# Joining stage: the residual times alpha is added by VectorE on the way out of PSUM, not by a diagonal matmul on TensorE

## The chip, the cores and the metric

One Trainium2 chip, one core. The metric is the device time of one execution in microseconds (us), lower is better. Everything is computed in float32.

## What is computed

One inference step of a two-layer decoder trunk for 1024 prompt rows and 32 sample rows, D_MODEL = 1024. Layer 0 mixes tokens with a gated convolution and a linear recurrence, layer 1 with a Conformer convolution and latent attention. Each layer ends with a mixture of experts (16 experts, 2 for each token) and a LayerNorm over the sum of residual and expert outputs:

```
ALPHA = (2 * DEPTH) ** 0.25
...
xp = layer_norm(ALPHA * xp + mp, ln_mix_g[l], ln_mix_b[l])
...
xp = layer_norm(ALPHA * xp + moe(xp, w_router, b_router, w_exp_in[l], w_exp_out[l]), ln_ffn_g[l], ln_ffn_b[l])
...
def moe(x, ...):
    ...
    y_assign = yb[dest].reshape(n_tok, TOP_K, -1)
    return jnp.einsum('tk,tkd->td', gate.astype(x.dtype), y_assign).reshape(shape)
```

The step that matters here is the last one of a layer: for each token, ALPHA times its residual plus gate 1 times the row of its first expert plus gate 2 times the row of its second, and the LayerNorm of that.

## The kernel before, in words

The kernel is one program with a hand-written instruction stream for each engine. Semaphores order the engines. The stages follow one another: mixer of layer 0, its output projection with LayerNorm (`*_mix`), routing (`*_route`), experts (`*_experts`), the join (`*_ffn`), and the same for layer 1. The join of layer 1 ends the kernel.

The tokens are cut into NT = 9 tiles of P = 128 rows (the last holds the 32 sample rows). The experts leave their output rows in DRAM (`yb`), the mixers' stage has left the residual rows there (`xm`). The join runs over t = 0 to 8, with three buffers of each kind (t % 3) and two pairs of PSUM banks (t % 2):

- **GpSimd** (`pool_ffn`, L915) gathers the two expert rows of every token of tile t into `y1` and `y2` (in the tile `wo`), two indirect DMAs a tile. From t = 3 on it waits for `f_sum` of tile t-3, that is until TensorE has read the buffers.
- **SyncE** (`sp_ffn`) loads the residual of tile t+3 into `xres` (in `xrn`, L900) once `f_sum` of tile t is there, and then stores the finished tile t (L902) after `n_ln`. `xres` of tiles 0 to 2 is loaded before the stage, in `sp_experts`.
- **ScalarE** (`act_ffn`) makes two diagonal matrices of gates for each tile (L955, L956) and once in a layer `alphas`, the identity times ALPHA (L950). It computes the square root for the LayerNorm (L569), and in layer 0 it copies the transposed tile into `xT` (L962).
- **TensorE** (`pe_ffn`) adds in PSUM (`add_up`): `alphas` times the residual (L929, two matmuls of 128x512), then the two diagonal matrices times the gathered rows (L933, four matmuls). The profile shows every such matmul as two rows. The first part waits for the residual, for the diagonals (`f_diag`) and for the pair of banks to be free, which is `f_free` of tile t-2; the second part for the gather (`f_g`). In layer 0, `turn(t - 1)` follows `add_up(t)`: it waits for the normalized tile t-1 (`n_ln`) and transposes it (L491, 8 matmuls) for layer 1. In layer 1 there is no `turn`.
- **VectorE** (`dve_ffn`) waits for `f_sum` and reads the sum from PSUM twice: statistics of the two halves (L981) and their aggregation (L982), then the subtraction of the mean times the gain (L989), which raises `f_free`. After ScalarE's root come the reciprocal (L992) and the last multiply-add (L994), which raises `n_ln`.

The mixers' stage (`dve_mix`) does its own residual addition on VectorE already: L601 multiplies the residual by ALPHA and adds the projection from PSUM, and L587, L589, L610, L612 and L613 are its LayerNorm, reading SBUF. `mul_add` is a helper for a `scalar_tensor_tensor` instruction (L255 in the profile).

```
def mul_add(out, x, scalar, acc):
    return nc.vector.scalar_tensor_tensor(out, x, scalar, acc, ALU.mult, ALU.add)
```

Of the kernel before, what the change touches and what calls it, by code (L numbers as in the profile page):

```python
# [18 lines left out]
ACT = mybir.ActivationFunctionType  # L19
AX = mybir.AxisListType  # L20

P = 128
D = 1024
# [8 lines left out]
ALPHA = 4.0 ** 0.25  # L32
# [51 lines left out]
def build(nc, io):  # L84
    ctx = contextlib.ExitStack()
    with ctx:
        sems = {}

        def sem(name):
            if name not in sems:  # L90
                sems[name] = ctx.enter_context(nc.semaphore(name))
            return sems[name]

        def keep(name, shape, dt=F32):
            return ctx.enter_context(nc.sbuf_tensor(name, shape, dt))

        def phase(stack):
            return lambda name, shape, dt=F32: stack.enter_context(nc.sbuf_tensor(name, shape, dt))

        PS = ctx.enter_context(nc.psum_tensor("PS", [P, 8, 512], F32))  # L100
# [5 lines left out]
        ident, ones, tri = cst[:, C_ID:C_ID + P], cst[:, C_ONE:C_ONE + P], cst[:, C_TRI:C_TRI + P]  # L106
# [6 lines left out]
        stat = keep("stat", [P, 2, 6])  # L113
        mv = keep("mv", [P, 2])
# [4 lines left out]
        lng, lnb = lngb[:, 0, :], lngb[:, 1, :]  # L119
# [85 lines left out]
        with contextlib.ExitStack() as st:  # L205
            sb = phase(st)
            yst = sb("yst", [P, 3, KD, P])
            xrn = sb("xrn", [P, 6, D])
            xres, xn = xrn[:, 0:3, :], xrn[:, 3:6, :]
            sx = sb("sx", [P, D])  # L210
            xts = sb("xts", [P, KD, P])
            lgp = yst[:, 0, 0, :]
            rt = [sb(f"rt{n}", [P, NT, EXPERTS]) for n in range(9)]
            rs = [sb(f"rs{n}", [P, NT, 4]) for n in range(6)]
            rk = [sb(f"rk{n}", [P, NT, 1]) for n in range(5)]
            cum = sb("cum", [P, NT + 1, EXPERTS])
            cnt = [sb(f"cnt{n}", [P, EXPERTS]) for n in range(4)]
            cnti = sb("cnti", [P, EXPERTS], I32)

            destf, hif, lof = (sb(n, [P, 2 * NT]) for n in ("destf", "hif", "lof"))  # L220
            hii = sb("hii", [P, 2 * NT], I32)
            table = sb("table", [P, NB], I32)
            ohl = wo[:, 0:3, :].rearrange("p a b -> p (a b)")[:, 0:2 * NT * P].rearrange("p (q c) -> p q c", c=P)
            ohh = wo[:, 3:5, :].rearrange("p a b -> p (a b)")[:, 0:2 * NT * NB].rearrange("p (q c) -> p q c", c=NB)


            w2s = sb("w2", [P, 2, F_EXP // P, D])
            w1 = [xT[:, :, 0:2 * F_EXP], yT[:, :, 0:2 * F_EXP], wo]
            w2 = [w2s[:, 0, :, :], w2s[:, 1, :, :], xrn[:, 0:4, :]]
            y1, y2 = wo[:, 0:3, :], wo[:, 3:6, :]  # L230
            ex1, ex2 = (yst[:, n, :, :].rearrange("p a b -> p (a b)") for n in (1, 2))
            gx = [ex1[:, 256 * n:256 * (n + 1)] for n in range(2)]
            xtb = ex1[:, 512:768].rearrange("p (k t) -> p k t", t=GR)
            idx2 = sb("idx2", [P, 2], I32)
            ex0 = yst[:, 0, :, :].rearrange("p a b -> p (a b)")
            dg = ex0[:, 0:6 * P].rearrange("p (s k c) -> p s k c", s=3, k=2)
            alphas = ex0[:, 6 * P:7 * P]
            sg, hb = ex2[:, 0:P], ex2[:, P:2 * P]
            ht = ex2[:, 2 * P:3 * P].rearrange("p (k t) -> p k t", t=GR)
            ysb = ex2[:, 3 * P:7 * P].rearrange("p (a c) -> p a c", a=2)  # L240
# [13 lines left out]
        def mul_add(out, x, scalar, acc):  # L254
            return nc.vector.scalar_tensor_tensor(out, x, scalar, acc, ALU.mult, ALU.add)  # L255
# [639 lines left out]
        def sp_ffn(sp, l):  # L895
            out = io["x1"] if l == 0 else io["y"]
            for t in range(NT):
                if t + 3 < NT:
                    sp.wait_ge(sem("f_sum"), 9 * l + t + 1)
                    sp.dma_start(xres[:, t % 3, :], xm[l][(t + 3) * P:(t + 4) * P, :]).then_inc(sem(f"n_in_x{t % 3}"), 16)  # L900
                sp.wait_ge(sem("n_ln"), 18 * l + 9 + t + 1)
                sp.dma_start(out[t * P:(t + 1) * P, :], xn[:, t % 3, :]).then_inc(sem(f"n_out{t % 3}"), 16)  # L902
            for s in range(3):
                sp.wait_ge(sem(f"n_out{s}"), 16 + 96 * l + 96)
# [14 lines left out]
        def pe_ffn(pe, l):  # L919

            def add_up(t):
                s = t % 3
                pe.wait_ge(sem(f"n_in_x{s}"), 96 * l + 48 + t // 3 * 16 + 16)
                pe.wait_ge(sem("f_diag"), 9 * l + t + 1)
                if t >= 2:
                    pe.wait_ge(sem("f_free"), 9 * l + t - 2 + 1)
                part(pe)
                for n in range(2):
                    nc.tensor.matmul(PS[:, 2 - t % 2 * 2 + n, :], alphas, xres[:, s, n * 512:(n + 1) * 512], start=True, stop=False)  # L929
                pe.wait_ge(sem(f"f_g{s}"), 96 * l + t // 3 * 32 + 32)  # L930
                for n in range(2):
                    for k, y in enumerate((y1, y2)):
                        ins = nc.tensor.matmul(PS[:, 2 - t % 2 * 2 + n, :], dg[:, s, k, :], y[:, s, n * 512:(n + 1) * 512], start=False, stop=(k == 1))  # L933
                ins.then_inc(sem("f_sum"), 1)

            def turn(t):
                if l == 0:
                    pe.wait_ge(sem("n_ln"), 9 + t + 1)
                    pe.wait_ge(sem("n_tpo"), 1 + 9 + t)
                    pe_transpose(xn[:, t % 3, :])  # L940

            for t in range(NT):
                add_up(t)
                if t > 0:
                    turn(t - 1)
            turn(NT - 1)

        def act_ffn(act, A, l):
            AC = nc.scalar.activation
            A(AC(alphas, ident, ACT.Copy, scale=ALPHA))  # L950

            def diagonals(t):
                if t >= 3:
                    act.wait_ge(sem("f_sum"), 9 * l + t - 3 + 1)
                A(AC(dg[:, t % 3, 0, :], ident, ACT.Copy, scale=gate[:, t, 0:1]))  # L955
                AC(dg[:, t % 3, 1, :], ident, ACT.Copy, scale=gate[:, t, 1:2]).then_inc(sem("f_diag"), 1)  # L956

            def channel_major(t):
                if l == 0:
                    act.wait_ge(sem("n_tp"), 9 + t + 1)  # L960
                    part(act)
                    AC(xT[:, :, t * P:(t + 1) * P], PS[:, 4:6, :].rearrange("p a (b c) -> p (a b) c", c=P), ACT.Copy).then_inc(sem("n_tpo"), 1)  # L962

            for t in range(3):
                diagonals(t)
            for t in range(NT):
                root(act, 18 * l + 9 + t)
                if t + 3 < NT:
                    diagonals(t + 3)
                if t > 0:  # L970
                    channel_major(t - 1)
            channel_major(NT - 1)

        def dve_ffn(dve, D, l):
            n0 = 18 * l + 9
            dve.wait_ge(sem("n_in_w"), 64 * l + 64)
            for t in range(NT):
                s, bank = t % 3, 2 - t % 2 * 2
                dve.wait_ge(sem("f_sum"), 9 * l + t + 1)
                for h in range(2):  # L980
                    D(nc.vector.bn_stats(stat[:, h, :], PS[:, bank + h, :]))  # L981
                nc.vector.bn_aggr(mv[:, :], stat[:, :, :].rearrange("p a b -> p (a b)")).then_inc(sem("n_var"), 1)  # L982
                dve.wait_ge(sem("n_var"), n0 + t + 1)
                dve.wait_ge(sem(f"n_out{s}"), 16 + 96 * l + 48 + t // 3 * 16)
                if l == 0 and t >= 3:
                    dve.wait_ge(sem("n_tp"), 9 + t - 3 + 1)
                part(dve)
                halves = lambda x: x.rearrange("p (a b) -> p a b", a=2)
                nc.vector.scalar_tensor_tensor(halves(xn[:, s, :]), PS[:, bank:bank + 2, :], mv[:, 0:1], halves(lng), ALU.subtract, ALU.mult  # L989
                                               ).then_inc(sem("f_free"), 1)  # L990
                dve.wait_ge(sem("n_sd"), n0 + t + 1)
                D(nc.vector.reciprocal(rstd[:, :], sd[:, :]))  # L992
                dve.wait_ge(sem("f_free"), 9 * l + t + 1)
                nc.vector.scalar_tensor_tensor(xn[:, s, :], xn[:, s, :], rstd[:, :], lnb, ALU.mult, ALU.add).then_inc(sem("n_ln"), 1)  # L994
# [992 lines left out]
```

## Time and profile before

| | |
|---|---|
| median of 3 runs | 2420.28 us (2417.83 to 2423.64) |
| profiled execution, its own time | 2424.82 us |
| its span | 2423.0 us |
| mean granted TensorE clock | 0.953 |
| PE (TensorE matmul) busy | 2158.9 us, 89% |
| DVE (VectorE) busy | 989.7 us, 41% |
| ACT (ScalarE) busy | 430.1 us, 18% |
| POOL (GpSimd) busy | 261.7 us, 11% |
| DMA | 382.89 MB, mean 158 GB/s |

All times of single instructions below are from the one profiled execution. A granted clock of 1.00 is 2.4 GHz, 0.50 is 1.2 GHz. Busy shares of the whole span mix stages that are limited by different things; the joins lie at about 947 to 1012 us (layer 0) and 2358 to 2420 us (layer 1).

### The profile page before, as it was taken

How to read it: one execution, taken by the hardware profiler on the slowest of the kernel's cores; microseconds unless marked ns; L12 is line 12 of the kernel's file. 1: busy time of each engine (PE TensorE's matmuls, PEld its weight loads, DVE VectorE, ACT ScalarE, POOL GpSimd, SP SyncE). 2: the span in 40 equal slices, each digit the busy share in tenths (PEclk: the TensorE clock that was granted, in tenths of full speed). 3: DMA queues.
4: the chain of work that ended last, by engine and by line, in shares of the span. 5: the costliest groups of instructions: out<-in, count | busy, mean ns of one | idle time of the engine just before them, and what ended most of it. 6: DMA issues, size and time to landing. Idle time of an engine off the chain costs nothing. (4 is left out here: it accounts for less than half of the span.)

```text
span 2423.0 us, 52060 instructions
## 1 busy us (share of the span) xinstructions
PE 2158.9 (89%) x21060; PEld 1377.1 (57%) x21061; DVE 989.7 (41%) x1936; ACT 430.1 (18%) x888; POOL 261.7 (11%) x430
## 2 busy tenths in 40 slices
PE   5999999939999998699989999899899499899987
PEld 3666654426666665366555555666444266576653
DVE  1334244342222222549786667445433422222226
ACT  1323221100000001211114544333211000000011
POOL 0000000002122222102010000010000022122212
PEclk9999999969999999899998999999999699999998
DMA  6111223256877844711030000554232548755847
GB/s 215 36 36 36 87 85 134 72 224 256 310 266 298 324 184 142 264 41 39 18 113 6 6 5 28 211 206 180 85 144 77 211 178 322 296 217 182 346 154 286
DMA packets 148590, 382.89 MB, mean 158 GB/s; under 512 B 11592, under 2 KB 71128, under 8 KB 146472
## 3 DMA queue, kind: packets, MB, share of 16 engines
q1 hardware_dynamic: 110160, 276.62, 30.8%
q0 software_dynamic: 16480, 82.77, 9.2%
q10 hardware_dynamic: 21880, 22.55, 2.8%
q8 instruction: 47, 0.77, 0.1%
q14 instruction: 23, 0.19, 0.0%
HBM read 336.89 MB, written 45.00 MB: 158 GB/s over the span
## 5 line engine op out<-in xcount | busy, mean ns | idle before, releaser
L306 PE MATMUL PS<-xT,W 128*128 128x352 f32 x960 | 287.9, 463 | 28.8 <-ACTq L315 28.8
L501 PE MATMUL PS<-wo,yT 128*128 128x512 f32 x576 | 259.9, 601 | 0.6 <-issue 0.6
L306 PEld LDWEIGHTS PS<-xT,W 128*128 128x128 f32 x960 | 183.9, 192 | 131.3 <-ACTq L315 28.5
L790 PE MATMUL PS<-xT,yst 128*32 128x256 f32 x3648 | 213.2, 385 | 29.6 <-DVE yst L861 19.3
L1025 PE MATMUL PS<-xT,W 128*128 128x352 f32 (+1 forms) x672 | 202.4, 464 | 14.4 <-DMA W<-in_w_in_odd 14.4
L801 PE MATMUL PS<-w,yst 128*32 128x256 f32 x3360 | 203.4, 379 | 13.1 <-DVE yst L876 12.5
L861 DVE STREAM_TRANSPOSE yst<-yst 128x256 f32<-128x256 f32 x150 | 66.8, 445 | 353.4 <-PE PS L790 335.2
L790 PEld LDWEIGHTS PS<-xT,yst 128*32 128x32 f32 x3648 | 142.4, 111 | 90.8 <-issue 40.6
L790 PE MATMUL PS<-yT,yst 128*32 128x256 f32 x3072 | 176.0, 379 | 11.9 <-issue 11.9
L836 ACT ACTIVATE yst<-PS 128x128 f32<-128x128 f32 x150 | 41.7, 278 | 804.9 <-PE PS L790 702.8
L1025 PEld LDWEIGHTS PS<-xT,W 128*128 128x128 f32 (+1 forms) x672 | 126.6, 189 | 89.9 <-issue 25.1
L501 PEld LDWEIGHTS PS<-wo,yT 128*128 128x128 f32 x576 | 106.2, 192 | 118.9 <-issue 118.8
L790 PE MATMUL PS<-wo,yst 128*32 128x256 f32 x2880 | 164.8, 379 | 7.6 <-issue 7.6
L801 PEld LDWEIGHTS PS<-w,yst 128*32 128x32 f32 x3360 | 129.9, 110 | 67.4 <-issue 20.5
L775 POOL DMA_INDIRECT yst<-xm,idx x150 | 145.8, 972 | 118.6 <-POOL idx L772 117.4
L790 PEld LDWEIGHTS PS<-yT,yst 128*32 128x32 f32 x3072 | 119.4, 110 | 60.6 <-issue 17.2
L790 PEld LDWEIGHTS PS<-wo,yst 128*32 128x32 f32 x2880 | 111.4, 110 | 53.7 <-issue 13.2
L255 DVE SCALAR_TENSOR_TENSOR yT<-wo,odp,yT 128x1024 f32<-128x1024 f32 x100 | 132.4, 1324 | 3.4
L772 POOL COPY idx<-table 128x1 int32 x150 | 27.2, 182 | 946.5 <-DVE yst L861 530.4
L876 DVE COPY yst<-PS 128x256 f32<-128x256 f32 x150 | 61.2, 408 | 125.3 <-DMA yb<-yst 120.8
L871 DVE STREAM_TRANSPOSE yst<-yst 128x128 f32<-128x128 f32 x150 | 46.8, 312 | 151.2 <-PE PS L801 150.0
L601 DVE SCALAR_TENSOR_TENSOR sx<-xrn,PS 128x1024 f32<-128x1024 f32 x18 | 22.0, 1222 | 174.7 <-PE PS L501 161.4
(359 smaller groups left out, 2515.4 us busy)
## 6 DMA issues: line engine op xcount, KB each, us to landing
xT<-in_w_exp_in SPq DMA_DIRECT2D x24, 2048.0 KB
w<-in_w_exp_out SPq DMA_DIRECT2D x22, 2048.0 KB, 14.3
yT<-in_w_exp_in SPq DMA_DIRECT2D x20, 2048.0 KB
wo<-in_w_exp_in SPq DMA_DIRECT2D x20, 2048.0 KB, 13.8
xrn<-in_w_exp_out SPq DMA_DIRECT2D x10, 2048.0 KB, 14.9
yb<-yst ACTq DMA_DIRECT2D x150, 128.0 KB
W<-in_w_in_even SPq DMA_DIRECT2D x20, 512.0 KB, 4.0
xm<-xrn SPq DMA_DIRECT2D x18, 512.0 KB, 2.9
```

What stands on the lines that cost most here:

```text
L255: return nc.vector.scalar_tensor_tensor(out, x, scalar, acc, ALU.mult, ALU.add)
L306: ins = nc.tensor.matmul(PS[:, n % 5, 0:CW], W5[:, p, k, :], xT[:, k, c * CW:(c + 1) * CW], start=(k == 0), stop=(k == KD - 1))
L501: ins = nc.tensor.matmul(PS[:, mix_bank(t) + n, :], yT[:, (k + 4 * l) % KD, t * P:(t + 1) * P], wo[:, k, n * 512:(n + 1) * 512], start=(fi ...
L772: nc.gpsimd.tensor_copy(idx2[:, n:n + 1], table[:, bass.ds(g, 1)]).then_inc(sem(u + "idx"), 1)
L775: pool.indirect_dma_start(out=gx[n], out_offset=None, in_=x, in_offset=bass.IndirectOffsetOnAxis(ap=idx2[:, n:n + 1].bitcast(U32), axis=0) ...
L790: ins = nc.tensor.matmul(PS[q * GR:(q + 1) * GR, 0, 0:2 * P], xtb[:, k, :], w1[s][:, k, q * 2 * P:(q + 1) * 2 * P], start=(k == 0), stop=( ...
L801: ins = nc.tensor.matmul(PS[q * GR:(q + 1) * GR, 1, 0:2 * P], ht[:, k, :], w2[s][:, k, q * 2 * P:(q + 1) * 2 * P], start=(k == 0), stop=(k ...
L836: nc.scalar.activation(sg[:, :], PS[:, 0, 0:P], ACT.Silu).then_inc(sem(u + "sg"), 1)
L861: nc.vector.transpose(xtb[:, :, :].rearrange("p k t -> p (k t)"), gx[n]).then_inc(sem(u + "xtb"), 1)
L871: nc.vector.transpose(ht[:, :, :].rearrange("p k t -> p (k t)"), hb[:, :]).then_inc(sem(u + "ht"), 1)
L876: nc.vector.tensor_copy(ysb[:, n, :], PS[:, 1, 0:2 * P]).then_inc(sem(u + "y_out"), 1)
L1025: ins = nc.tensor.matmul(PS[0:m, (n0 + c) % 6, 0:CW], W4[:, slot, k, 0:m], xT[:, k, c * CW:(c + 1) * CW], start=(k == 0), stop=(k == KD - 1))
```

## The change

VectorE's new first instruction of a tile computes residual times ALPHA plus the sum of the two gated rows, reading the residual from SBUF and the sum from PSUM, and writes the result over the residual. It raises a new semaphore, `f_res`. Statistics and subtraction read that result from SBUF. TensorE's residual matmuls and `alphas` go, and its first gated matmul starts the accumulation. TensorE's wait for free banks is now for `f_res` of tile t-2; the wait for the loaded residual moves from TensorE to VectorE; SyncE's load of the residual of tile t+3 waits for `f_free` of tile t (the subtraction has read the buffer) instead of `f_sum`.

```
@@ sp_ffn
-                    sp.wait_ge(sem("f_sum"), 9 * l + t + 1)
+                    sp.wait_ge(sem("f_free"), 9 * l + t + 1)
                     sp.dma_start(xres[:, t % 3, :], xm[l][(t + 3) * P:(t + 4) * P, :]).then_inc(sem(f"n_in_x{t % 3}"), 16)
@@ pe_ffn
             def add_up(t):
                 s = t % 3
-                pe.wait_ge(sem(f"n_in_x{s}"), 96 * l + 48 + t // 3 * 16 + 16)
                 pe.wait_ge(sem("f_diag"), 9 * l + t + 1)
                 if t >= 2:
-                    pe.wait_ge(sem("f_free"), 9 * l + t - 2 + 1)
+                    pe.wait_ge(sem("f_res"), 9 * l + t - 2 + 1)
+                pe.wait_ge(sem(f"f_g{s}"), 96 * l + t // 3 * 32 + 32)
                 part(pe)
                 for n in range(2):
-                    nc.tensor.matmul(PS[:, 2 - t % 2 * 2 + n, :], alphas, xres[:, s, n * 512:(n + 1) * 512], start=True, stop=False)
-                pe.wait_ge(sem(f"f_g{s}"), 96 * l + t // 3 * 32 + 32)
-                for n in range(2):
                     for k, y in enumerate((y1, y2)):
-                        ins = nc.tensor.matmul(PS[:, 2 - t % 2 * 2 + n, :], dg[:, s, k, :], y[:, s, n * 512:(n + 1) * 512], start=False, stop=(k == 1))
+                        ins = nc.tensor.matmul(PS[:, 2 - t % 2 * 2 + n, :], dg[:, s, k, :], y[:, s, n * 512:(n + 1) * 512], start=(k == 0), stop=(k == 1))
                 ins.then_inc(sem("f_sum"), 1)
@@ act_ffn
-            A(AC(alphas, ident, ACT.Copy, scale=ALPHA))
@@ dve_ffn
+                halves = lambda x: x.rearrange("p (a b) -> p a b", a=2)
+                dve.wait_ge(sem(f"n_in_x{s}"), 96 * l + 48 + t // 3 * 16 + 16)
                 dve.wait_ge(sem("f_sum"), 9 * l + t + 1)
+                mul_add(halves(xres[:, s, :]), halves(xres[:, s, :]), ALPHA, PS[:, bank:bank + 2, :]).then_inc(sem("f_res"), 1)
+                dve.wait_ge(sem("f_res"), 9 * l + t + 1)
                 for h in range(2):
-                    D(nc.vector.bn_stats(stat[:, h, :], PS[:, bank + h, :]))
+                    D(nc.vector.bn_stats(stat[:, h, :], xres[:, s, h * 512:(h + 1) * 512]))
...
-                halves = lambda x: x.rearrange("p (a b) -> p a b", a=2)
-                nc.vector.scalar_tensor_tensor(halves(xn[:, s, :]), PS[:, bank:bank + 2, :], mv[:, 0:1], halves(lng), ALU.subtract, ALU.mult
-                                               ).then_inc(sem("f_free"), 1)
+                nc.vector.scalar_tensor_tensor(xn[:, s, :], xres[:, s, :], mv[:, 0:1], lng, ALU.subtract, ALU.mult).then_inc(sem("f_free"), 1)
```

The lines of the changed kernel stand 1 to 4 lower in number. How the streams read, TensorE in the join of layer 0 first (`xrn` is the residual or the normalized tile, `wo` the gathered rows, `cst` the identity). Before:

```order
L929 MATMUL PS<-xrn,yst 128x512 x2
L933 MATMUL PS<-wo,yst 128x512 x4
L929 MATMUL PS<-xrn,yst 128x512 x2
L933 MATMUL PS<-wo,yst 128x512 x4
L491 MATMUL PS<-cst,xrn 128x128 x8
L929 MATMUL PS<-xrn,yst 128x512 x2
L933 MATMUL PS<-wo,yst 128x512 x4
```

And now:

```order
L929 MATMUL PS<-wo,yst 128x512 x8
L490 MATMUL PS<-cst,xrn 128x128 x8
L929 MATMUL PS<-wo,yst 128x512 x4
L490 MATMUL PS<-cst,xrn 128x128 x8
L929 MATMUL PS<-wo,yst 128x512 x4
```

Between two transposes there are four matmuls where there were six; tiles 0 and 1 follow each other directly.

VectorE on the first tile of a join, with the semaphores that each row waits for (`dve_step` is VectorE's own). Before:

```order
L981 BN_STATS stat<-PS 128x6 [waits f_sum,n_in_w]
L981 BN_STATS stat<-PS 128x6 [waits dve_step]
L982 BN_AGGR mv<-stat 128x2 [waits dve_step]
L989 SCALAR_TENSOR_TENSOR xrn<-PS,mv,lngb 128x1024 [waits n_var,n_out0]
L992 RECIPROCAL rstd<-sd 128x1 [waits n_sd]
L994 SCALAR_TENSOR_TENSOR xrn<-xrn,rstd,lngb 128x1024 [waits f_free,dve_step]
```

And now, up to the next tile's first row:

```order
L254 SCALAR_TENSOR_TENSOR xrn<-xrn,PS 128x1024 [waits f_sum,n_in_x0,n_in_w]
L979 BN_STATS stat<-xrn 128x6 [waits f_res]
L979 BN_STATS stat<-xrn 128x6 [waits dve_step]
L980 BN_AGGR mv<-stat 128x2 [waits dve_step]
L986 SCALAR_TENSOR_TENSOR xrn<-xrn,mv,lngb 128x1024 [waits n_var,n_out0]
L988 RECIPROCAL rstd<-sd 128x1 [waits n_sd]
L990 SCALAR_TENSOR_TENSOR xrn<-xrn,rstd,lngb 128x1024 [waits f_free,dve_step]
L254 SCALAR_TENSOR_TENSOR xrn<-xrn,PS 128x1024 [waits f_sum,n_in_x1]
```

One instruction of 128x1024 stands ahead of the statistics; the next tile's one waits for no step of VectorE's own.

## Rows read from the trace of the kernel before

**Rows 1.** Busy time by stretch (PE, PEld, DVE, ACT, POOL; clock, DMA share, GB/s).

```profile
963.00:1012.00 49.00, 45.72 (x155) 23.56 (x153) 35.67 (x51) 13.47 (x27) 9.37 (x10) 0.99 0.74 270
2374.00:2415.00 41.00, 41.00 (x97) 18.03 (x95) 33.96 (x48) 6.52 (x20) 11.23 (x12) 1.00 0.84 320
```

**Rows 2.** Chain of waits, join of layer 1 (start, duration, what).

```profile
2374.14 1.72 PE PS L929 x4
2375.86 3.43 PE PS L933 x8
```

**Rows 3.** Timeline, join of layer 1 (start, duration, engine, line; idle before in brackets).

```profile
2367.88 6.26 PE L933 MATMUL PS<-wo,yst 128*128 128x512 f32 x8 [5.90 <-DMA wo<-yb,dest]
...
2374.25 1.43 DVE L981 BATCH_NORM_STATS2 stat<-PS 128x6 f32<-128x512 f32 x2 [17.49 <-PE PS L933]
...
2379.33 1.43 DVE L981 BATCH_NORM_STATS2 stat<-PS 128x6 f32<-128x512 f32 x2 [0.56 <-PE PS L933]
...
2381.18 1.28 DVE L989 SCALAR_TENSOR_TENSOR xrn<-PS,mv,lngb 128x1024 f32<-128x1024 f32 x1 [0.17 <-DVE mv L982]
...
2382.38 0.15 DVE L992 RECIPROCAL rstd<-sd 128x1 f32<-128x1 f32 x1
...
2382.57 1.28 DVE L994 SCALAR_TENSOR_TENSOR xrn<-xrn,rstd,lngb 128x1024 f32<-128x1024 f32 x1
...
2418.62 1.28 DVE L994 SCALAR_TENSOR_TENSOR xrn<-xrn,rstd,lngb 128x1024 f32<-128x1024 f32 x1
```

**Rows 4.** Timeline, join of layer 0, VectorE and TensorE.

```profile
960.62 1.43 DVE L981 BATCH_NORM_STATS2 stat<-PS 128x6 f32<-128x512 f32 x2 [18.63 <-PE PS L933]
...
1001.66 1.04 PE L491 MATMUL PS<-cst,xrn 128*128 128x128 f32 x8
1002.53 1.02 PE L929 MATMUL PS<-xrn,yst 128*128 128x512 f32 x2
...
1001.86 1.43 DVE L981 BATCH_NORM_STATS2 stat<-PS 128x6 f32<-128x512 f32 x2 [1.49 <-PE PS L933]
...
1007.88 1.43 DVE L981 BATCH_NORM_STATS2 stat<-PS 128x6 f32<-128x512 f32 x2 [1.49 <-PE PS L933]
...
1011.14 1.28 DVE L994 SCALAR_TENSOR_TENSOR xrn<-xrn,rstd,lngb 128x1024 f32<-128x1024 f32 x1
```

**Rows 5.** Timeline, VectorE in the mixers' stage of layer 1.

```profile
1777.28 1.22 DVE L601 SCALAR_TENSOR_TENSOR sx<-xrn,PS 128x1024 f32<-128x1024 f32 x1 [9.59 <-PE PS L501]
1778.53 1.42 DVE L587 BATCH_NORM_STATS2 stat<-sx 128x6 f32<-128x512 f32 x2
```

**Rows 6.** Groups of VectorE instructions by form, whole span (busy us, mean ns | idle before).

```profile
L255 DVE SCALAR_TENSOR_TENSOR yT<-wo,odp,yT 128x1024 f32<-128x1024 f32 x100 | 132.4, 1324 | 3.4
...
L981 DVE BATCH_NORM_STATS2 stat<-PS 128x6 f32<-128x512 f32 x36 | 25.2, 699 | 52.6 <-PE PS L933 52.0
L587 DVE BATCH_NORM_STATS2 stat<-sx 128x6 f32<-128x512 f32 x36 | 25.0, 694 | 1.2
...
L610 DVE SCALAR_TENSOR_TENSOR xrn<-sx,mv,lngb 128x1024 f32<-128x1024 f32 x18 | 23.1, 1284 | 3.3 <-DVE mv L589 3.3
L989 DVE SCALAR_TENSOR_TENSOR xrn<-PS,mv,lngb 128x1024 f32<-128x1024 f32 x18 | 23.1, 1284 | 3.2 <-DVE mv L982 3.2
...
L601 DVE SCALAR_TENSOR_TENSOR sx<-xrn,PS 128x1024 f32<-128x1024 f32 x18 | 22.0, 1222 | 174.7 <-PE PS L501 161.4 <-DMA xrn<-x 13.3
```

**Rows 7.** DMA issues, 2350 to 2423 us (count, KB each, median us to landing).

```profile
xrn<-xm SPq DMA_DIRECT2D x6, 512.0 KB, 7.4
wo<-yb,dest POOLq DMA_INDIRECT x18, 6.5
```

**Rows 8.** Busy time by stretch: two before and after a clock fall, one of experts.

```profile
1541.00:1543.60 2.60, 0.42 (x4) 0.45 (x5) 2.42 (x3) 2.23 (x4) 0.00 (x0) 1.00 0.00 0
1544.00:1547.00 3.00, 3.00 (x16) 3.00 (x15) 1.09 (x2) 1.03 (x2) 0.00 (x0) 0.50 0.00 0
...
2093.00:2106.00 13.00, 10.79 (x192) 7.15 (x192) 2.84 (x8) 0.56 (x2) 2.31 (x4) 1.00 0.31 119
```

More of the change, by code:

```diff
@@ L236, in build @@
             dg = ex0[:, 0:6 * P].rearrange("p (s k c) -> p s k c", s=3, k=2)
-            alphas = ex0[:, 6 * P:7 * P]
             sg, hb = ex2[:, 0:P], ex2[:, P:2 * P]
```

## The prediction

> **What bounds the kernel now.** I read the page's totals first. TensorE is busy 89% of the span, VectorE 41%, but such shares are averages over stages, and the change touches one stage, which runs twice: the join of layer 0 (about 947 to 1012 us) and that of layer 1 (2358 to 2420 us, the end of the kernel). In the steady part of both, TensorE is the busy engine [rows 1]: 41.00 of 41.00 us in layer 1, at a granted clock of 1.00, against 33.96 us for VectorE and 11.23 us for GpSimd; DMA moves 320 GB/s.
>
> The chain of waits says the same [rows 2]: from 2374.14 us on it consists of TensorE alone, 1.72 us for the four residual matmuls (the profile shows each 128x512 matmul of the program as two) and 3.43 us for the eight gated ones, tile after tile, with no wait between. One tile takes 1.72 + 3.43 = 5.15 us. Only behind the last matmul does VectorE's normalization stand on the path.
>
> VectorE's work on one tile of layer 1 is in [rows 3]: statistics start at 2379.33, the subtraction at 2381.18, the reciprocal at 2382.38 and the last multiply-add at 2382.57 for 1.28 us. That is 3.24 us to the start of the last instruction and 4.52 us to its end, and VectorE had idled 0.56 us for the sum. In layer 0 the transposes of the previous tile come on top for TensorE, and VectorE idles 1.49 us in a tile [rows 4].
>
> The two stages in numbers: VectorE's first statistics in layer 1 start at 2374.25 and its last multiply-add ends at 2418.62 + 1.28 = 2419.90: **45.65 us** [rows 3]. In layer 0 they run from 960.62 to 1011.14 + 1.28 = 1012.42: **51.80 us** [rows 4].
>
> **What the change removes.** On TensorE 36 program matmuls, 4 profile rows of 0.43 us for each of 18 tiles: 18 x 1.72 = 31 us of TensorE time, all of it on the path as it stands. Without them TensorE needs 3.43 us a tile in layer 1, and in layer 0 3.43 + 0.87 us (the transposes of one tile start at 1001.66, the matmuls behind them at 1002.53 [rows 4]). ScalarE's scaled identity goes too; it ran once a layer, ahead of the first gather's landing, and is worth nothing.
>
> **What it adds.** On VectorE one pass of 128x1024 a tile that multiplies the residual, adds the sum from PSUM and writes SBUF. The mixers' stage has just this form at L601: it starts at 1777.28, lasts 1.22 us, and the statistics that depend on it start at 1778.53, 1.25 us later [rows 5]. The added time per tile is 1.25 us.
>
> **Do the moved reads get cheaper?** Statistics and subtraction now read SBUF, not PSUM. The rows by form give 699 ns from PSUM and 694 ns from SBUF for the statistics, 1284 ns for either subtraction [rows 6]. I take no difference. Here a rule of the Trainium skill speaks against that ("VectorE: DVE Perf Modes", section "The TRN2 errata — SBUF-src ops pay a fixed extra latency per instruction"): its table gives VectorE a fixed part of 58 cycles with an SBUF source and 120 with a PSUM source at 0.96 GHz, so by it three instructions a tile would lose some 65 ns each, an estimate of 0.19 us a tile and 3.4 us over 18 tiles, which would turn the sum below from +5.9 into +2.5. The rows disagree with the rule.
>
> **VectorE's period.** From one tile's first instruction to the next: 1.25 + 3.24 + the last instruction. The next tile's addition doesn't depend on that one. An independent VectorE instruction starts 0.08 us before the one ahead ends: the reciprocal, which doesn't read what the subtraction writes, starts at 2382.38 against 2381.18 + 1.28 = 2382.46 [rows 3]. So 1.28 - 0.08 = 1.20, and the period is **5.69 us**: above the 5.15 us of layer 1, below the 6.02 us of layer 0 (1001.86 to 1007.88 [rows 4]). **VectorE becomes the bound in both.** A stage then takes 8 x 5.69 + (1.25 + 4.52) = 51.29 us from the first sum.
>
> - Layer 1: 51.29 - 45.65 = **+5.64 us**.
> - Layer 0: 51.29 - 51.80 = **-0.51 us**.
>
> The first sum of a stage isn't moved: the residual matmuls before it ran in the gather's shadow, TensorE waited 5.90 us for the gather and then ran eight matmuls in 6.26 us at the low clock [rows 3]. That stays.
>
> **Queues that are moved past.** TensorE's tile t now waits for the addition of tile t-2 and no longer for its subtraction, so the two PSUM banks come free earlier; in layer 1 it is ready at about 1.25 + 3.43 = 4.7 us after that tile starts, and needed 2 x 5.69 = 11.4 us after it: 6.7 us to spare. GpSimd's gathers wait for the same sum as before, so they are issued early and land in 6.5 us [rows 7]. SyncE's reload of the residual buffer now waits for the subtraction of tile t, which ends 1.25 + (2381.18 - 2379.33) + 1.28 = 4.4 us after the tile starts; behind it in SyncE's queue stands only the store of the same tile, which has to wait for an even later instruction. The reload lands in 7.4 us [rows 7] and is needed at 3 x 5.69 = 17.1 us: about 5 us to spare, 4.4 + 7.4 against 17.1. These cost nothing; if landing took over 12.7 us, VectorE would wait for it. Where TensorE's stall would go next: nowhere on the path.
>
> **The clock.** Sparse work can lower TensorE's clock. In this trace TensorE was busy 0.42 of 2.60 us up to 1543.60, still at 1.00, and from 1544 to 1547, busy throughout, it shows 0.50 [rows 8], the 1.2 GHz level. In layer 0 of the changed kernel tile 1's sum is done some 3.4 us after tile 0's, and TensorE then stands until tile 0 is normalized, 5.77 us after: a gap of about 2.4 us as well. Behind it come 0.87 us of transposes and 3.43 us of matmuls, due in 5.69 us with some 0.5 us of latencies: 0.9 us to spare at 2.4 GHz. A low stretch like that one, 3.00 us at least, loses 1.5 us or a little more, so tile 2 comes some **0.8 us** late (0 if the clock holds, 3.4 us if it stays low through the whole burst of 4.3 us and lengthens it to 8.6). Later in layer 0 TensorE is busy about 4.4 of 5.69 us, 77%; the expert loop, busy 10.79 of 13.00 us or 83%, kept 1.00 [rows 8]. In layer 1 the 6.7 us to spare swallow any such stretch.
>
> **Sum.** 5.64 - 0.51 + 0.8 = **+5.9 us**. On the profiled execution's own 2424.82 us that is 2430.7; that execution lies 4.5 us above the median of 2420.28, and on the median the forecast is **2426.2 us**. A difference under 0.2% (4.84 us) can hardly be told from none here: the three runs of before span 5.8 us.
>
> **Bounds.** Below: if an SBUF operand is cheaper by the one operand difference that the rows do show (1284 - 1222 = 62 ns, L610 against L601 [rows 6], in fact with the opposite sign), three instructions give 0.19 us a tile, 18 x 0.19 = 3.4 us less; no clock loss takes another 0.8. Above: the in-place multiply-add at L255 takes 1324 ns instead of 1222 [rows 6], 18 x 0.10 = 1.8 us; a start 0.04 us behind the last instruction in place of 0.08 before it, 16 x 0.12 = 1.9 us; clock up to 2.6 more. I take the values that match in form, nearest in the trace. That gives +1.7 to +12.2 us, and with some 2 us of spread between runs most of it lies in **2421.5 to 2433.5**.
>
> **Rivals.**
> - **Not slower (0.09).** Statistics, subtraction and the last step run shorter because the sum comes from SBUF. At 62 ns for each of three instructions the period is 5.50 and the time 2420.3 + 5.9 - 3.4 = 2422.8, within 0.2%. It decides from a period of 5.62 us down (5.9 - 4.84 = 1.1 us over 18 tiles). Against it: 699 and 694, 1284 and 1284 [rows 6]. The rule of the Trainium skill quoted above ("VectorE: DVE Perf Modes") leads to this case; the trace disagrees with it.
> - **The clock keeps falling in layer 0 (0.14).** If each of seven further tiles starts late by about 1 us, the time is 2433; were it low throughout, TensorE would need 8.6 + 0.1 us a tile against 5.69, and 7 x 3.0 = 21 us more. For it: the fall before 1544 and TensorE idle for a quarter of every tile. Against: the expert loop's 1.00.
> - **The residual comes late (0.03).** The later reload becomes VectorE's wait. At 2 us in each of six tiles and two layers it is 24 us, 2450. Against: 5 us to spare, and less DMA traffic per us than now.
> - **Faster (0.04).** TensorE's 31 us count and VectorE's pass hides: with VectorE at its present 4.52 - 0.08 = 4.44 us a tile, layer 1 would need 8 x 4.44 + 4.52 = 40.0 us and layer 0 as much, -5.6 and -11.8, or 2403. VectorE has only some 0.6 us idle in a tile of layer 1 for 1.25 us of work, so nothing supports it.
> - That the removed matmuls were no load is excluded by the chain, which is made of them.
>
> **Chances.** The forecast has 0.70. Its +5.9 lies only 1.1 above the bound of 4.84, and by the spread of runs about a quarter of it (0.17) would read as no change. Slower: 0.53 + 0.14 + 0.03 = 0.70; same: 0.17 + 0.09 = 0.26; faster: 0.04.
>
> **What the changed profile should show.** No residual matmuls; in both joins VectorE without idle time except some 0.1 to 0.4 us behind the aggregation, tiles 5.69 us apart; the chain of waits through VectorE in place of TensorE; the new addition at 1.22 us, statistics at 0.69 us, subtraction at 1.28 us; TensorE busy about 3.6 of 5.7 us in layer 1; a granted clock of 0.50 for some us near the second tile of layer 0. The prediction is wrong if VectorE waits for TensorE or a transfer after the first tiles, if its period is under 5.6 or over 5.9 us, or if anything outside the two joins moves.

## The result, and the profile after

| | before | changed |
|---|---|---|
| median | 2421.87 us, 7 runs (2417.83 to 2423.69) | 2429.72 us, 7 runs (2428.15 to 2431.76) |
| ratio | | 1.0033, 95% interval 1.0021 to 1.0044 |
| profiled execution, span | 2424.82, 2423.0 us | 2431.76, 2430.0 us |
| PE busy | 2158.9 us | 2132.1 us |
| DVE busy | 989.7 us | 1009.9 us |
| join of layer 0, from VectorE's first instruction to the end of its last | 51.80 us | 52.22 us |
| join of layer 1, same | 45.65 us | 51.27 us |

The change makes the kernel 7.85 us (0.33%) slower. In the one profiled execution of each kernel the two joins together grow by 6.04 us, of which 5.62 us lie in the join of layer 1. VectorE's idle time ahead of the first sum of a stage didn't grow: 18.63 and 18.58 us in layer 0, 17.49 and 16.98 us in layer 1. The timeline of VectorE in layer 1, in the changed kernel, has the tile that answers to [rows 3], and the stage's last instruction:

```profile
2375.57 1.22 DVE L254 SCALAR_TENSOR_TENSOR xrn<-xrn,PS 128x1024 f32<-128x1024 f32 x1 [16.98 <-PE PS L929]
...
2380.07 1.28 DVE L990 SCALAR_TENSOR_TENSOR xrn<-xrn,rstd,lngb 128x1024 f32<-128x1024 f32 x1
2381.28 1.21 DVE L254 SCALAR_TENSOR_TENSOR xrn<-xrn,PS 128x1024 f32<-128x1024 f32 x1
2382.53 1.42 DVE L979 BATCH_NORM_STATS2 stat<-xrn 128x6 f32<-128x512 f32 x2
2383.98 0.21 DVE L980 BATCH_NORM_AGGREGATE mv<-stat 128x2 f32<-128x12 f32 x1
2384.38 1.28 DVE L986 SCALAR_TENSOR_TENSOR xrn<-xrn,mv,lngb 128x1024 f32<-128x1024 f32 x1 [0.18 <-DVE mv L980]
2385.58 0.15 DVE L988 RECIPROCAL rstd<-sd 128x1 f32<-128x1 f32 x1
2385.77 1.28 DVE L990 SCALAR_TENSOR_TENSOR xrn<-xrn,rstd,lngb 128x1024 f32<-128x1024 f32 x1
2386.97 1.21 DVE L254 SCALAR_TENSOR_TENSOR xrn<-xrn,PS 128x1024 f32<-128x1024 f32 x1
...
2425.56 1.28 DVE L990 SCALAR_TENSOR_TENSOR xrn<-xrn,rstd,lngb 128x1024 f32<-128x1024 f32 x1
```

The addition (L254) starts before the last step ahead of it has ended (2380.07 + 1.28 = 2381.35 against 2381.28), tiles follow every 5.69 us, and the only idle time that a row shows is the 0.18 us behind the aggregation. TensorE, which had no gap in [rows 2], now has one nearly everywhere:

```profile
2383.16 3.67 PE L929 MATMUL PS<-wo,yst 128*128 128x512 f32 x8 [0.86 <-DMA wo<-yb,dest]
2390.69 8.80 PE L929 MATMUL PS<-wo,yst 128*128 128x512 f32 x16 [3.86 <-DMA wo<-yb,dest]
2400.13 3.67 PE L929 MATMUL PS<-wo,yst 128*128 128x512 f32 x8 [0.64 <-DMA wo<-yb,dest]
2405.99 3.67 PE L929 MATMUL PS<-wo,yst 128*128 128x512 f32 x8 [2.19 <-DMA wo<-yb,dest]
```

In layer 0 tiles follow every 5.71 us, with one exception:

```profile
967.62 1.96 PE L490 MATMUL PS<-cst,xrn 128*128 128x128 f32 x8 [2.56 <-DVE xrn L990]
969.38 4.45 PE L929 MATMUL PS<-wo,yst 128*128 128x512 f32 x8
973.66 1.04 PE L490 MATMUL PS<-cst,xrn 128*128 128x128 f32 x8
```
```profile
973.94 1.22 DVE L254 SCALAR_TENSOR_TENSOR xrn<-xrn,PS 128x1024 f32<-128x1024 f32 x1 [0.67 <-PE PS L929]
```

TensorE stood for 2.56 us, and the eight transposes that follow take 1.96 us instead of 1.04. The busy times by stretch show the granted clock at 0.51 there, and at 1.00 on either side of it:

```profile
962.00:966.70 4.70, 3.06 (x8) 1.04 (x6) 4.37 (x7) 0.99 (x3) 3.13 (x3) 1.00 0.61 192
967.60:970.90 3.30, 3.27 (x10) 2.43 (x11) 3.00 (x5) 0.47 (x2) 0.78 (x1) 0.51 0.80 264
971.20:975.00 3.80, 3.80 (x17) 2.08 (x16) 3.10 (x4) 1.16 (x2) 0.90 (x1) 1.00 0.97 375
```

VectorE waits 0.67 us for tile 2's sum.

One view disagrees with this reading. The chain of waits of the changed kernel, from 2350 us on, doesn't name VectorE in the middle of the stage but the gathers (DMA wo<-yb,dest at 28.0% of that stretch):

```profile
2379.47 1.30 POOL wo L914
2380.78 0.31 issue
2381.08 9.36 DMA wo<-yb,dest
2390.45 0.25 issue
2390.69 5.38 PE PS L929 x8
2396.07 0.26 issue
2396.33 1.51 POOL wo L914
2397.84 0.30 issue
2398.14 7.60 DMA wo<-yb,dest
2405.74 0.25 issue
2405.99 3.69 PE PS L929 x8
2409.71 1.22 DVE xrn L254
```

So two theories were put to the test. **V:** VectorE bounds both joins. **G:** the gathers bound the join of layer 1, and the loss has to do with TensorE's new waits.

### The profile page after: what moved, and what is told of

Same layout as the page of the kernel before. It is cut to its first block and busy times, and to the rows that moved or that the text cites. A ratio compares the mean times of both kernels' runs of the same rounds, so it can differ in the third digit from the quotient of the medians.

```text
span 2430.0 us, 51948 instructions
## 1 busy us (share of the span) xinstructions
PE 2132.1 (88%) x20988; PEld 1364.9 (56%) x20989; DVE 1009.9 (42%) x1954; ACT 428.9 (18%) x886; POOL 266.0 (11%) x430
## 5 line engine op out<-in xcount | busy, mean ns | idle before, releaser
L254 DVE SCALAR_TENSOR_TENSOR yT<-wo,odp,yT 128x1024 f32<-128x1024 f32 x100 | 132.4, 1324 | 3.4
L929 PE MATMUL PS<-wo,yst 128*128 128x512 f32 x144 | 72.2, 653 | 32.8 <-DMA wo<-yb,dest 31.4
```

## Experiments

Each kernel is compared with before on its own chip. The joins (in us) are read from each kernel's timeline as in the table above, from one profiled execution of each.

| kernel | ratio to before, 95% interval | join of layer 0 | join of layer 1 |
|---|---|---|---|
| before | 1 | 51.80 | 45.65 |
| changed | 1.0033 (1.0021 to 1.0044) | 52.22 | 51.27 |
| changed again | 1.0028 (1.0018 to 1.0039) | 51.45 | 51.27 |
| addition alone | 1.0037 (1.0025 to 1.0048) | 54.70 | 51.31 |
| removal alone | 0.9979 (0.9966 to 0.9992) | 44.88 | 45.39 |
| half an addition | 0.9986 (0.9976 to 0.9995) | 46.66 | 46.47 |
| first mix | 0.9989 (0.9980 to 0.9998) | 48.04 | 46.13 |
| clock fill | 1.0035 (1.0023 to 1.0047) | 51.45 | 51.26 |
| late waits | 1.0033 (1.0020 to 1.0046) | 51.46 | 51.28 |
| second mix | 0.9970 (0.9959 to 0.9981) | 48.11 | 45.39 |

### Half an addition

```
-                mul_add(halves(xres[:, s, :]), halves(xres[:, s, :]), ALPHA, PS[:, bank:bank + 2, :])...
+                mul_add(xres[:, s, 0:512], xres[:, s, 0:512], ALPHA, PS[:, bank, :])...
```

> The changed kernel with the new pass over 512 of the 1024 columns: the residual of the other half isn't multiplied and its gated sum isn't added. Theory V: the pass takes 0.69 us instead of 1.22, the period 5.16 instead of 5.69, 8 x 5.16 + 5.24 = 46.5 us for a join (-4.7 each): -9.5 us against the changed kernel, about 2 us below before, ratio 0.999. Rival G: the gathers keep the join of layer 1 at 51 us, and the kernel stays within 5 us of the changed one, ratio above 1.001.

Measured: joins of 46.66 and 46.47 us, 5.56 and 4.80 us shorter than the changed kernel's (4.79 and 4.80 against the second execution of it, below). Two tiles of its timeline of VectorE, layer 1:

```profile
2373.19 0.68 DVE L254 SCALAR_TENSOR_TENSOR xrn<-xrn,PS 128x512 f32<-128x512 f32 x1
2373.90 1.42 DVE L979 BATCH_NORM_STATS2 stat<-xrn 128x6 f32<-128x512 f32 x2
...
2378.35 0.68 DVE L254 SCALAR_TENSOR_TENSOR xrn<-xrn,PS 128x512 f32<-128x512 f32 x1
```

The pass is 0.53 us shorter (0.68 against 1.21) and so is the tile (5.16 against 5.69). TensorE, the gathers and every wait are those of the changed kernel, so G is refuted: a stage held by gathers would not have followed VectorE's instruction. As half of the columns lack their gated sum, layer 1 of this kernel may route tokens otherwise; its join and the number and size of its transfers are comparable, the total only roughly (expected 0.999, measured 0.9986).

### Late waits

```
-                    pe.wait_ge(sem("f_res"), 9 * l + t - 2 + 1)
+                    pe.wait_ge(sem("f_free"), 9 * l + t - 2 + 1)
...
-                if t + 3 < NT:
-                    sp.wait_ge(sem("f_free"), 9 * l + t + 1)
-                    sp.dma_start(xres...)
                 sp.wait_ge(sem("n_ln"), 18 * l + 9 + t + 1)
                 sp.dma_start(out...)
+                if t + 3 < NT:
+                    sp.wait_ge(sem("f_free"), 9 * l + t + 1)
+                    sp.dma_start(xres...)
```

> The changed kernel with both earlier or later waits worse: TensorE waits for the subtraction of tile t-2 again (bank free 3 us later), and SyncE stores tile t before it reloads the residual buffer (reload some 1.7 us later). Theory V with the slack as predicted (6.7 us for TensorE in layer 1, 5 us for the reload): no change, joins of 51.3 and 52.2 us within 0.2. Rival G (gathers or TensorE's start hold VectorE in layer 1, as the chain of waits shows): a later start of TensorE and of its gathers shows up as VectorE idling for the sum, join of layer 1 2 us longer or more.

Measured: joins of 51.46 and 51.28 us. Layer 1 is unchanged, and layer 0 is as in the execution of the changed kernel in which the clock held (51.45, below). The last burst of TensorE in layer 1 starts 38.61 us after VectorE's first addition (2416.98 - 2378.37), 35.46 us after it in the changed kernel (2411.03 - 2375.57). Two bursts also lose time to the clock, and VectorE still never waits for a sum behind the first:

```profile
2394.25 3.67 PE L929 MATMUL PS<-wo,yst 128*128 128x512 f32 x8 [2.01 <-DVE xrn L986]
2399.93 5.37 PE L929 MATMUL PS<-wo,yst 128*128 128x512 f32 x8 [2.01 <-DVE xrn L986]
2405.62 3.67 PE L929 MATMUL PS<-wo,yst 128*128 128x512 f32 x8 [0.32 <-issue]
```

The burst of 5.37 us in place of 3.67 is swallowed by the slack. The earlier release of the banks, which the change also brings, is worth nothing in these joins, and the reload's place in SyncE's queue costs nothing.

### The addition alone

```
+                dve.wait_ge(sem(f"n_in_x{s}"), 96 * l + 48 + t // 3 * 16 + 16)
                 dve.wait_ge(sem("f_sum"), 9 * l + t + 1)
+                mul_add(halves(sx[:, :]), halves(xres[:, s, :]), ALPHA, PS[:, bank:bank + 2, :]).then_inc(sem("f_res"), 1)
+                dve.wait_ge(sem("f_res"), 9 * l + t + 1)
                 for h in range(2):
                     D(nc.vector.bn_stats(stat[:, h, :], PS[:, bank + h, :]))
```

SyncE's reload of the residual waits for `f_res` here, as VectorE reads the buffer too.

> Before, plus the new VectorE pass of 128x1024 in every tile (its result goes to a scratch buffer; TensorE keeps its residual matmuls, statistics wait for the new pass but read PSUM). Theory V (VectorE is the bound of both joins): period 5.69 us in layer 1, so +5.6 us there; in layer 0 TensorE's 6.02 us stay the bound and only the tail grows by 1.25 us; +6.9 us, ratio 1.0028. Rival G (the gathers bound the join of layer 1, as the chain of waits of the changed kernel names them; the loss has to do with TensorE's new waits): no added wait for a gather, so under +2 us, ratio below 1.001.

Measured: ratio 1.0037; layer 1 51.31 us, that is +5.66, the whole loss of the change there with all of TensorE's matmuls in place. TensorE's relief in layer 1 is therefore worth nothing once the pass is there. Layer 0 became 54.70 us where 53.05 were expected. The timeline shows tiles of 6.02 and 6.20 us in turn, with VectorE waiting for the sum:

```profile
980.49 1.22 DVE L255 SCALAR_TENSOR_TENSOR sx<-xrn,PS 128x1024 f32<-128x1024 f32 x1 [0.22 <-PE PS L933]
...
986.69 1.22 DVE L255 SCALAR_TENSOR_TENSOR sx<-xrn,PS 128x1024 f32<-128x1024 f32 x1 [0.39 <-PE PS L933]
```

What I had missed is a loop over two tiles: tile t+1's sum stands in TensorE's queue behind the transposes of tile t-1, and these wait for VectorE's whole tile t-1. VectorE's 5.77 us and then 0.87 and 5.15 us of TensorE make 11.79 us of the 12.22 measured for two tiles; the remaining 0.4 us are left for the gaps between one engine's end and the next one's start. Of the 1.65 us above the expectation, 0.6 lie in the first tile, which VectorE now holds at 5.73 us (5.09 before), 0.5 in the second (6.49 us), and 0.6 in the six that follow. So in layer 0 the change's two halves do belong together: with the addition but without the removal the stage is 54.70 us, with both it is 51.45 to 52.22 us.

### The removal alone

```
-                for n in range(2):
-                    nc.tensor.matmul(..., alphas, xres[:, s, n * 512:(n + 1) * 512], start=True, stop=False)
```

The first gated matmul starts the accumulation here, and all waits stay.

> Before without the residual matmuls and without any residual addition: the residual is left out of the result. Theory V: VectorE needs 4.44 us a tile, TensorE 3.43 (4.30 in layer 0), and the next bound is the transfers, some 2.1 MB a tile at the 415 GB/s that the trace shows at most, 5.05 us. Layer 1: 8 x 5.05 + 4.5 = 44.9 against 45.65, -0.8 us, down to -5.6 if transfers don't bind. Layer 0: -7 to -12. Together -8 to -17 us, ratio 0.993 to 0.997. Rival G: gathers already bound layer 1 at 5.69 us a tile, so that layer stays at 51 us and the whole gains at most 2 us.

Measured: ratio 0.9979, interval 0.9966 to 0.9992, a smaller gain than the 0.993 to 0.997 expected; joins of 44.88 and 45.39 us. In layer 0 that is -6.92 us, in layer 1 only -0.26 us, each short of what was expected. Without its residual this kernel routes tokens otherwise in layer 1, so its total isn't comparable to the last microsecond; the join's instructions and transfers are of the same number and size. VectorE runs tiles of 4.43 us, and twice (3.40 and 1.80 us) waits for a sum, that is for gathers. The first of the two waits:

```profile
2385.58 1.28 DVE L992 SCALAR_TENSOR_TENSOR xrn<-xrn,rstd,lngb 128x1024 f32<-128x1024 f32 x1
2390.27 1.43 DVE L979 BATCH_NORM_STATS2 stat<-PS 128x6 f32<-128x512 f32 x2 [3.40 <-PE PS L931]
```
```profile
2374.68 10.12 DMA wo<-yb,dest
...
2395.91 10.21 DMA wo<-yb,dest
```

The first fence is its timeline, the second its chain of waits: the gathers ahead of the two waits take 10 us to land, while the median of all 18 is 7.1 us, against 6.5 before [rows 7]. Here they are the bound, and averaged over the stage a tile takes (45.39 - 4.52) / 8 = 5.11 us. With an addition that costs nothing, the change would by this run have won 0.3 us in layer 1. So G's ranking of the gathers is right one step further on: they come next behind VectorE and TensorE, at a join of 45.39 us and not of 51.

### The changed kernel again, and the clock

> The changed kernel once more. Theory V: joins of 51.3 us (layer 1) and 51.3 us plus the time lost to TensorE's clock (layer 0), 6 us more than before in all; the time above that in the first measurement (7.85 us) was spread of the rest of the program, so ratio 1.0025 to 1.003. Rival R (the change also slows something outside the joins by about 2 us): ratio 1.0033 or more again, with more time outside the joins than before.

Measured: ratio 1.0028. The join of layer 1 is 51.27 us again, that of layer 0 is 51.45 us and not 52.22. The same kernel, after the same 2.56 us of idle time, kept the full clock this time:

```profile
967.09 1.09 PE L490 MATMUL PS<-cst,xrn 128*128 128x128 f32 x8 [2.56 <-DVE xrn L990]
968.02 3.60 PE L929 MATMUL PS<-wo,yst 128*128 128x512 f32 x8
972.80 1.09 PE L490 MATMUL PS<-cst,xrn 128*128 128x128 f32 x8 [1.18 <-DVE xrn L990]
```

The clock's term of the sum is thus 0.77 us in one execution and 0 in another. By the profiled executions the joins account for 6.04 us in the first case and 5.27 in the second, against measured differences of 7.85 us (interval 5.1 to 10.7) and, by the ratio, 6.8 us (4.4 to 9.5). Both intervals hold the joins' share, yet both medians lie 1.5 to 2 us above it. The ratio is the one that theory V expected, but the clock fill and the late waits, whose joins take the same time to 0.02 us, came to 1.0035 and 1.0033, some 8 us. Four measurements thus lie above the joins' share, which is 5.27 us or 1.0022 (6.04 in one execution).

The traces narrow down where the rest can lie. The last copy of the expert stage of layer 0, ahead of the first join, starts at 941.57 to 948.24 us in kernels that are identical up to there, so that stretch varies by itself. Behind the first join stand the mixers' stage of layer 1 (here from its first residual addition to its last) and its routing (from there to the first copy of the experts' stage), the same instructions in every kernel. Five kernels have the full pass in every tile: changed, changed again, clock fill, late waits and addition alone.

| us (granted clock) | before | the five | removal alone, half an addition, both mixes |
|---|---|---|---|
| mixers' stage, layer 1 | 121.56 (0.99) | 122.85 to 122.99 (0.97) | 121.41 to 121.69 (0.99) |
| routing, layer 1 | 65.68 (0.61) | 64.76 to 64.97 (0.63) | 63.65 to 64.00 (0.63 to 0.65) |

Together the five kernels need 2 us more there than the four, without an exception, and 0.4 to 0.7 us more than the single trace of before. Whether the change brings this about stays open: the mixers' stage of layer 0, which runs ahead of everything that was changed, shows the same two lengths (119.63 and 119.81 us at 0.99 in the changed kernel's second execution and in before, 120.70 to 121.20 at 0.97 in the other eight). Rival R is neither shown nor excluded.

The second kernel of this section looks into the clock:

```
                 add_up(t)
+                if l == 0 and t == 1:
+                    for n in range(2):
+                        nc.tensor.matmul(PS[:, 6, :], ones, cst[:, 0:512], start=True, stop=True)
```

> The changed kernel with two more matmuls of 128x512 (ones times constants, into a bank that nobody reads) behind tile 1's sum in layer 0, where TensorE stood for 2.56 us. If the low clock from 967 us on comes from that idle stretch, the granted clock stays at 1.00, tile 1's burst takes 4.3 us and VectorE no longer waits 0.67 us for tile 2: join of layer 0 51.4 to 51.5 us instead of 52.2. If the clock falls for another reason, the join stays at 52.2 us. Too small for the times; it is read from the trace.

Measured: the idle stretch shrank from 2.56 to 0.85 us, the clock stayed at 1.00, and the join of layer 0 took 51.45 us. That is what was expected, but the unfilled kernel did the same in its second execution, so this run doesn't show that the fill prevents the fall.

### Two mixes

The first mix takes the residual by TensorE for even tiles and by VectorE for odd ones. Of its edit only VectorE's part is shown; the waits of TensorE and SyncE follow the same rule:

```
+                if t % 2:
+                    src = halves(xres[:, s, :])
+                    mul_add(src, src, ALPHA, PS[:, bank:bank + 2, :]).then_inc(sem("f_res"), 1)
```

> A mix: even tiles take the residual by TensorE as before, odd tiles by VectorE as in the change. Theory V: VectorE needs (4.44 + 5.69) / 2 = 5.07 us a tile, TensorE 4.29 in layer 1 and 5.16 in layer 0 plus a wait of 0.4 in every second tile. Layer 1: 8 x 5.07 + 4.5 = 45.1 us (-0.6 against before); layer 0: 8 x 5.38 + 4.5 = 47.6 (-4.2). Together -4.8 us against before, ratio 0.998, and 11 to 12 us under the changed kernel. Rival G: layer 1 is held by the gathers at 51 us; ratio above 1.000.

Measured: ratio 0.9989, joins of 48.04 and 46.13 us. Layer 0 gains 3.76 us of the expected 4.2. Layer 1 is 1 us above the expectation, and so 0.48 us slower than before. All of it lies in one wait of VectorE (1.03 us for tile 4's sum), as TensorE waited for a residual that landed late:

```profile
2383.99 2.85 PE L934 MATMUL PS<-xrn,yst 128*128 128x512 f32 x4 [2.03 <-DMA xrn<-xm]
```

VectorE releases its residual buffer late (tile 1's subtraction ends at 2378.57), and the next user is TensorE, which wants it early. The second mix lets VectorE keep one buffer in layer 1 (tiles 1, 4, 7), and issues TensorE's residual matmuls ahead of the transposes in layer 0:

```
+        def byV(l, t):
+            return t % 2 == 1 if l == 0 else t % 3 == 1
...
                 add_up(t)
+                if l == 0 and t + 1 < NT and not byV(l, t + 1):
+                    residual(t + 1)
```

> A mix again, with the two waits mended that the first mix showed. Layer 0: odd tiles by VectorE; for even tiles the residual matmuls are issued ahead of the transposes of the tile before, in TensorE's idle time: TensorE needs 5.16 us a tile, join 8 x 5.16 + 4.5 = 45.8 us (48.04 in the first mix). Layer 1: tiles 1, 4 and 7 by VectorE, so that a buffer that comes free late is next used by VectorE again: VectorE 4.86, TensorE 4.58 a tile, transfers 5.05 us, join 44.9 to 45.3 us. Both: 6.4 to 6.8 us under before, ratio 0.9973. If the residual for tile t+1 lands late, the transposes queued behind it are late too and layer 0 stays at 48 us or more; ratio 0.9985.

Measured: ratio 0.9970, 2416.30 us against 2423.65, the best kernel of the study. Layer 1 came to 45.39 us, near the expectation. Layer 0 stayed at 48.11 us, the case named last in the expectation:

```profile
985.92 1.98 PE L940 MATMUL PS<-xrn,yst 128*128 128x512 f32 x4 [0.36 <-DMA xrn<-xm]
...
997.41 1.98 PE L940 MATMUL PS<-xrn,yst 128*128 128x512 f32 x4 [0.89 <-DMA xrn<-xm]
```

The hoisted matmuls wait for the residual, with the transposes queued behind them; VectorE waits 0.79 and 1.26 us for the sums of tiles 6 and 8. The joins explain 3.95 of the 7.35 us. Between the joins the trace of the second mix is 3.58 us shorter than that of before (1358.25 against 1361.83 us), though both run the same instructions there; why isn't shown.

## Why the prediction was right

- **The bound.** VectorE became the bound of both joins. Shown by half an addition (the tile follows the pass, 0.53 for 0.53 us) and by late waits (TensorE's start and the reload can be later without effect).
- **The added pass.** 1.22 us forecast, 1215 ns on average measured; the dependent statistics start 1.25 us after it (2381.28 to 2382.53), as in [rows 5]. The in-place form didn't cost the 1324 ns of the upper bound.
- **The period.** 5.69 us forecast, 5.69 in layer 1 and 5.71 in layer 0. That the next tile's addition overlaps the end of the last step, taken from the reciprocal in [rows 3], held.
- **Moved reads.** 694 ns for the statistics and 1285 ns for the subtraction from SBUF, against 699 and 1284 from PSUM [rows 6]:

```profile
L979 DVE BATCH_NORM_STATS2 stat<-xrn 128x6 f32<-128x512 f32 x36 | 25.0, 694 | 1.2
...
L986 DVE SCALAR_TENSOR_TENSOR xrn<-xrn,mv,lngb 128x1024 f32<-128x1024 f32 x18 | 23.1, 1285 | 3.4 <-DVE mv L980 3.4
...
L254 DVE SCALAR_TENSOR_TENSOR xrn<-xrn,PS 128x1024 f32<-128x1024 f32 x18 | 21.9, 1215 | 36.2 <-PE PS L929 36.2
```

  The rule of the Trainium skill ("VectorE: DVE Perf Modes", section "The TRN2 errata — SBUF-src ops pay a fixed extra latency per instruction"), a fixed part of 58 cycles for an SBUF source against 120 for a PSUM source, is not borne out by these rows. The 0.19 us a tile estimated from it didn't appear (2 x 5 - 1 = 9 ns did), and with it the rival "not slower" fell.
- **Layer 1.** +5.64 us forecast, +5.62 measured.
- **Layer 0.** -0.51 us plus 0.8 for the clock, +0.29 forecast; +0.42 in one execution and -0.35 in the other. The clock's term exists as described, 0.77 us, but not in every execution: of the three traces with this idle stretch of 2.56 us (the changed kernel twice, late waits) one shows it. That the profiled execution of the first measurement was such a one is luck. The rival in which the clock falls again in every tile doesn't hold in either trace: the later gaps, 1.66 us once and then 1.18 us, kept the clock.
- **The slack.** It sufficed, as late waits shows, but its size was wrong. The forecast gave TensorE 6.7 us to spare in layer 1, from its bank and its matmuls alone. The gathers, which land in a median of 7.6 us instead of 6.5, and the low clock take part of that. Tile 4's matmuls end at 2390.69 + 5.38 = 2396.07, and VectorE adds that tile here:

```profile
2398.34 1.22 DVE L254 SCALAR_TENSOR_TENSOR xrn<-xrn,PS 128x1024 f32<-128x1024 f32 x1
```

  That leaves 2.3 us, the least in the stage; tile 7 has 5.7 us.
- **The sum.** +5.9 us forecast, +7.85 measured (interval 5.1 to 10.7). The forecast of 2426.2 us lies 3.5 us under the median of 2429.72; 1.6 us of that is the median of before, 2420.28 us in its first three runs and 2421.87 in all seven. The terms inside the joins add up to 6.04 us. The other 1.8 us lie outside them, where the prediction had that nothing moves; whether they are spread is open (see the table of the mixers' stage). That the total came out near the forecast doesn't confirm that step. The check by "VectorE in the chain of waits" failed for half the stage, and says nothing about the bound. The chain enters VectorE's addition of tile 6 at 2409.71 from matmuls that end at 2405.99 + 3.67 = 2409.66, but these are tile 7's, needed only at 2415.39. The two merely came at the same time.

## What to carry to other kernels

An engine with low busy time over the span can still be 83% busy [rows 1] in the very stage to which work is moved: add the moved pass to that engine's period in that stage and compare the sum with the period before. Ask what bounds next even if the move were free; here the removal alone left 5.11 us a tile in layer 1 against TensorE's 5.15, so there was nothing to win there. Where two engines are both close to the bound, splitting the tiles between them can beat giving all to either; here it did in layer 0 (48.04 and 48.11 us against 51.80 and 51.45), and in layer 1 only once the waits for the buffers were right (46.13, then 45.39, against 45.65).

## What was not expected of the hardware

- The same kernel with the same idle stretch of 2.56 us fell to the 1.2 GHz level in one execution and stayed at 2.4 GHz in the next. The bursts ahead of the stretch weren't alike: the sixteen matmul rows took 9.95 us in the first and 8.71 in the second (8.59 with the late waits, where the clock held too), so TensorE had been at the low clock for longer where it fell. A single trace gives such a term only with a spread, here 0 to 0.77 us.
- Gathers of the same size took 6.5 us (median, layer 1) before, 7.6 and 8.1 us in the two traces of the changed kernel and 7.1 us with the removal alone, with single ones of 9.4 to 10.2 us on the chains. With the late waits, whose tiles are as long as the changed kernel's, they took 6.6 us. A slower consumer doesn't explain that by itself, and the traffic reaches 420 GB/s in places in all of these traces. TensorE's bursts, behind which gathers are issued, are evenly spaced with the late waits and come in pairs in the changed kernel (8.80 us for sixteen rows); that this makes the difference wasn't tested.
